# A decoder layer on eight cores: transfers, attention and GLA tiles of the first block in another order

## The edit

The list of the first block is written anew. The tiles of the second block's `x` are issued ahead of it, but wait for the last chunk of the input projection. All eight attention halves stand between the projections, each `sc` at least one step before its `pv`, and the probabilities `PT` have two buffers, so the exponentials of a half wait for the `pv` of two halves before. The `ot` and `op` of a GLA tile stand behind the `o` of the next one. Casts of the feed-forward weights are put in from step 20 on and after every fifth step (before: from step 8, after every third and later fourth), and behind the first block after every third step instead of every second. The first half of `w_out` is issued right behind the input chunks; its second half (`WOF`) and two rows of `LNC` are issued by ScalarE's queue at the third `q` instead of by SyncE behind eight stores of `wi_s`; two more rows of `LNC` come behind the ninth store. The scaling into `W_OUT` moves from the first `ot` to the last `rg`.

```diff
-    steps = [step for step, _ in front_steps(0)][:12]
-    steps += [("xl", 1, j) for j in range(4)] if nblk > 1 else []
-    steps += e("sc0", "qg0", "qg1", "pv0", "sc1", "kg0", "kg1", "pv1", "sc2", "vg0", "pv2", "vg1", "sc3", "rg0", "pv3", "rg1")
-    steps += e("sc4", "kt0", "am0", "pv4") + n0("ln", 0) + [("sc", 0, 5), ("o", 0, 0)] + n0("m0", 0) + [("pv", 0, 5), ("og", 0, 0)]
-    steps += e("sc6", "kt1", "am1", "ot0", "pv6", "op0", "n10", "sc7") + [("o", 0, 1)] + e("m10", "pv7", "og1", "c10")
-    steps += e("kt2", "am2", "ot1", "op1", "n11", "t10") + [("o", 0, 2)] + e("m11", "og2", "c11")
-    steps += e("kt3", "am3", "ot2", "op2", "n12", "t11") + [("o", 0, 3)] + e("m12", "og3", "c12")
-    steps += e("ot3", "op3", "n13", "t12", "m13", "c13", "t13")
+    steps = [("xl", 1, j) for j in range(4)] if nblk > 1 else []
+    steps += [step for step, _ in front_steps(0)][:12]
+    steps += e("sc0", "qg0", "sc1", "qg1", "pv0", "sc2", "kg0", "pv1", "sc3", "kg1", "pv2", "sc4", "vg0", "pv3", "sc5", "vg1", "pv4")
+    steps += n0("ln", 0) + e("sc6", "rg0", "pv5") + n0("m0", 0) + e("sc7", "kt0", "am0", "rg1", "pv6") + [("o", 0, 0)]
+    steps += e("kt1", "am1", "og0", "pv7", "ot0") + [("o", 0, 1)] + e("kt2", "am2", "og1", "op0", "n10", "ot1") + [("o", 0, 2)]
+    steps += e("kt3", "am3", "og2", "m10", "op1", "c10", "n11", "ot2") + [("o", 0, 3)] + e("og3", "m11", "op2", "t10", "c11", "n12")
+    steps += e("ot3", "m12", "op3", "t11", "c12", "n13", "t12", "m13", "c13", "t13")
     for n, step in enumerate(steps):
         order.append(step)
-        if n >= 8 and n % (3 if n < 24 else 4) == 0:
+        if n >= 20 and n % 5 == 0:
...
-        if casts and n and n % 2 == 0:
+        if casts and n and n % 3 == 0:
...
-        PT = sb("PT", [128, 2, TB], BF16)
+        PT = [sb(f"PT{i}", [128, 2, TB], BF16) for i in range(2)]
...
                 elif kind == "xl":
+                    if b == 1:
+                        on.wait_ge(m_wc[NWI - 1], 16)
...
-                    if kept == 8:
-                        for k in range(4):
-                            sp.dma_start(out=WOF[k][:], in_=w_out[1, :, k * 1024:(k + 1) * 1024]).then_inc(m_wof, 16)
-                        for k in range(2, 6):
-                            sp.dma_start(out=LNC[:, k, :], in_=lnv[k].partition_broadcast(128)).then_inc(m_lnc, 16)
+                    if kept == NWI:
+                        for k in range(4, 6):
+                            sp.dma_start(out=LNC[:, k, :], in_=lnv[k].partition_broadcast(128)).then_inc(m_ln2, 16)
...
-                elif kind == "qg" and b == 0 and i == 0:
-                    pool.dma_start(out=W_OUT[:, 0:4, :].rearrange("p k n -> p (k n)"), in_=w_out[0]).then_inc(m_wout, 16)
...
                         cast_in(2 * i + 2)
+                        if i == 3:
+                            pool.dma_start(out=W_OUT[:, 0:4, :].rearrange("p k n -> p (k n)"), in_=w_out[0]).then_inc(m_wout, 16)
...
                 elif kind == "q":
+                    if b == 0 and i == 2:
+                        for m in range(4):
+                            act.dma_start(out=WOF[m][:], in_=w_out[1, :, m * 1024:(m + 1) * 1024]).then_inc(m_wof, 16)
+                        for m in range(2, 4):
+                            act.dma_start(out=LNC[:, m, :], in_=lnv[m].partition_broadcast(128)).then_inc(m_lnc, 16)
...
                 elif kind == "rg":
...
+                    if T == 1:
+                        on.wait_ge(m_wof, 64)
+                        act.mul(out=C32[:, C_GN:C_GN + 1], in_=C32[:, C_GN:C_GN + 1], mul=0.5).then_inc(a_set, 1)
+                        on.wait_ge(a_set, 3)
+                        for k in range(4):
+                            act.activation(out=W_OUT[:, 4 + k, :], in_=WOF[k][:], func=AF.Identity,
+                                           scale=C32[:, C_GN:C_GN + 1]).then_inc(a_set, 1)
...
                 elif kind == "ot":
-                    if T == 0:
-                        on.wait_ge(m_wof, 64)
...
                 elif kind == "sc":
-                    on.wait_ge(p_pv, n)
-                    act.activation(out=PT[:, 0, :], in_=PB[bk[0]][:, :], func=AF.Exp).then_inc(a_pt, 1)
+                    on.wait_ge(p_pv, n - 1)
+                    act.activation(out=PT[k][:, 0, :], in_=PB[bk[0]][:, :], func=AF.Exp).then_inc(a_pt, 1)
```

More of the change, by code:

```diff
@@ L338, in build @@
         sem = lambda n: es.enter_context(nc.semaphore(n))
-        m_ln0, m_lnc, m_c16, m_c32, m_wg2, m_aug, m_btok, m_wgl, m_wout, m_wof = (
-            sem(n) for n in ("m_ln0", "m_lnc", "m_c16", "m_c32", "m_wg2", "m_aug", "m_btok", "m_wgl", "m_wout", "m_wof"))
+        m_ln0, m_lnc, m_c16, m_c32, m_wg2, m_aug, m_btok, m_wgl, m_wout, m_wof, m_ln2 = (
+            sem(n) for n in ("m_ln0", "m_lnc", "m_c16", "m_c32", "m_wg2", "m_aug", "m_btok", "m_wgl", "m_wout", "m_wof", "m_ln2"))
         m_x = [sem(f"m_x{i}") for i in range(12)]
@@ L493, in _ @@
                         on.wait_ge(a_pt, n0 + t + 1)
-                        v = PT[:, t, :].rearrange("p (g q) -> p g q", g=4)
+                        v = PT[n % 2][:, t, :].rearrange("p (g q) -> p g q", g=4)
                         pool.tensor_tensor(out=v, in0=v, in1=m.unsqueeze(1).broadcast_to([128, 4, 128]),
@@ L736, in _ @@
                         o, gc = pb[:, g * 65:(g + 1) * 65], slice(g * 128, (g + 1) * 128)
-                        pe.matmul(o, lhsT=PT[:, 0, gc], rhs=VS[:, j + 1, k, :], start=True, stop=False)
+                        pe.matmul(o, lhsT=PT[k][:, 0, gc], rhs=VS[:, j + 1, k, :], start=True, stop=False)
                         if t > 0:
-                            pe.matmul(o, lhsT=PT[:, 1, gc], rhs=VS[:, j, k, :], start=False, stop=False)
+                            pe.matmul(o, lhsT=PT[k][:, 1, gc], rhs=VS[:, j, k, :], start=False, stop=False)
                         ins = pe.matmul(o, lhsT=PTM[:, k, gc], rhs=VM[:, k, :], start=False, stop=True)
@@ L909, in _ @@
                     on.wait_ge(p_sc, ns + 1)
-                    on.wait_ge(p_pv, n)
-                    act.activation(out=PT[:, 0, :], in_=PB[bk[0]][:, :], func=AF.Exp).then_inc(a_pt, 1)
+                    on.wait_ge(p_pv, n - 1)
+                    act.activation(out=PT[k][:, 0, :], in_=PB[bk[0]][:, :], func=AF.Exp).then_inc(a_pt, 1)
                     if t > 0:
                         on.wait_ge(p_sc, ns + 2)
-                        act.activation(out=PT[:, 1, :], in_=PB[bk[1]][:, :], func=AF.Exp).then_inc(a_pt, 1)
+                        act.activation(out=PT[k][:, 1, :], in_=PB[bk[1]][:, :], func=AF.Exp).then_inc(a_pt, 1)
                     on.wait_ge(p_sc, ns + (3 if t > 0 else 2))
@@ L985, in _ @@
                     else:
-                        on.wait_ge(m_lnc, 64)
+                        on.wait_ge(m_lnc, 32)
                         on.wait_ge(d_h1, 2 * T + 2)
                         if kind == "n2":
+                            on.wait_ge(m_ln2, 32)
                             on.wait_ge(d_hr, 8 * b + 5 + i)
```

## What the kernel has to compute

```python
def hybrid_mixer(h, w_in, b_in, w_gate_lr2, b_gate_lr2, sinks, gla_norm_g, w_out):
    proj = jnp.einsum('bld,de->ble', h, w_in) + b_in
    q_s, k_s, v_s, q_g, k_g, v_g, r_g, g_lr = jnp.split(proj, cuts, axis=-1)
    o_s = sliding_window_gqa(q_s, k_s, v_s, sinks)        # window 128, 16 meta tokens, ALiBi, sinks
    log_g = jax.nn.log_sigmoid(g_lr @ w_gate_lr2 + b_gate_lr2) / 16
    o_g = chunked_gla(q_g, k_g, v_g, log_g)               # S_t = diag(exp(log_g_t)) S_{t-1} + k_t^T v_t
    o_g = rms_norm(o_g, gla_norm_g) * jax.nn.silu(r_g)
    return jnp.einsum('ble,ed->bld', jnp.concatenate([o_s, o_g], axis=-1), w_out)

def swiglu(h, w_gate, w_up, w_down):
    return (jax.nn.silu(h @ w_gate) * (h @ w_up)) @ w_down

h = layer_norm(jnp.concatenate([meta, x], axis=1), ln_in_g, ln_in_b)
h = layer_norm(ALPHA * h + hybrid_mixer(h, ...), ln1_g, ln1_b)
h = layer_norm(ALPHA * h + swiglu(h, ...), ln2_g, ln2_b)
return h[:, N_META:]
```

## Where the time went without the edit

| | us |
|---|---|
| time before, median of 3 runs | 1766.37 (1765.06 to 1767.57) |
| the profiled execution, its own time | 1765.64 |
| its span, slowest core (all cores 1758.1 to 1764.1) | 1764.1 |
| PE busy (matmul) | 1531.3 (87%) |
| PE busy in the first 300 us (sum of its windows) | 159.0 |
| DMA share in the windows from 20 to 160 us and from 220 to 280 us | 0.87 to 1.15 |
| DMA share in the windows from 160 to 220 us | 0.55 to 0.58 |
| DVE busy | 964.3 (55%) |
| ACT busy | 553.3 (31%) |
| POOL busy | 388.1 (22%) |
| granted TensorE clock, mean of the slowest core | 0.96 |

### One profiled run, no edit

How to read it: one execution, slowest core, us unless ns; L and a number is a source line. 1 busy time by engine, 2 the same in 40 slices (tenths; PEclk the granted TensorE clock), 3 DMA queues, 4 the chain that set the end, 5 groups by cost and what they waited for, 6 DMA issues and landing times.

```text
span 1764.1 us, 27148 instructions; the slowest of 8 cores (1758.1 to 1764.1 us)
## 1 busy us (share of the span) xinstructions
PE 1531.3 (87%) x9154; PEld 786.2 (45%) x9154; DVE 964.3 (55%) x1669; ACT 553.3 (31%) x1046; POOL 388.1 (22%) x367
## 2 busy tenths in 40 slices
PE   1933576999998999999998999999998999999996
PEld 1521234444554446444554446444554446444442
DVE  5243342565646565565646565565646565561734
ACT  2422231333423323333423323332433333331110
POOL 3132120331113211331113211331113211330101
PEclk9966787999999999999999999999999999999998
DMA  9997698323552246323552236323552234223542
GB/s 209 172 156 175 86 139 202 114 85 109 170 188 89 95 128 212 123 84 113 174 180 96 94 127 218 113 84 120 172 180 92 89 136 175 103 85 120 190 157 106
DMA packets 62344, 240.77 MB, mean 136 GB/s; under 512 B 7481, under 2 KB 7769, under 8 KB 61551
## 3 DMA queue, kind: packets, MB, share of 16 engines
q1 hardware_dynamic: 54962, 199.14, 34.0%
q0 software_dynamic: 7248, 39.88, 12.9%
HBM read 240.60 MB, written 38.80 MB: 158 GB/s over the span
## 4 chain that ended last, share of the span: by engine, by line
PE 70%; DVE 12%; issue 8%; DMA 3%; ACT 2%; POOL 2%; another core or an unknown queue 1%; DVEq 1%; SPq 0%; POOLq 0%; ACTq 0%
PE PB L534 47%; PE PB L766 16%; DMA WS<-wi_s 3%; DVE OGB L1096 2%; DVE LNS L932 1%; PE PB L558 1%; DVE LNS L933 1%; DVE TOK L1142 1%; DVE AT L1128 1%; ACT SGF L922 1%; DVE TOK L1115 1%; DVE SGF L1120 1%; DVE U L1080 1%; PE PB L721 1%
## 5 line engine op out<-in xcount | busy, mean ns | idle before, releaser
L534 PE MATMUL PB<-HT,WS 128*128 128x512 bf16 x3392 | 787.7, 384 | 24.6 <-DMA WS<-wi_s 16.3
L534 PEld LDWEIGHTS PB<-HT,WS 128*128 128x128 bf16 x3392 | 321.0, 99 | 400.3 <-issue 62.4
L766 PE MATMUL PB<-WS,AT 128*128 128x512 bf16 x1328 | 306.1, 381 | 22.1 <-DVE TOK L1142 11.3
L478 POOL TENSOR_TENSOR LNS<-LNS,C 128x1 f32<-128x1 f32 (+1 forms) x97 | 141.5, 1459 | 827.6 <-DVE LNS L937 827.4
L1120 DVE SCALAR_TENSOR_TENSOR SGF<-SGF,PB 128x512 f32<-128x512 f32 x176 | 120.8, 686 | 265.9 <-ACT SGF L922 265.9
L495 POOL TENSOR_TENSOR PT<-PT,C 128x512 bf16<-128x512 bf16 x126 | 164.1, 1316 | 416.9 <-ACT PT L911 406.8
L922 ACT ACTIVATE SGF<-PB 128x512 f32<-128x512 f32 x176 | 104.9, 596 | 409.3 <-PE PB L534 302.4
L766 PEld LDWEIGHTS PB<-WS,AT 128*128 128x128 bf16 x1328 | 127.2, 98 | 174.4 <-issue 37.2
L946 DVE SCALAR_TENSOR_TENSOR TOK<-TOK,LNS,LNC 128x1024 f32<-128x1024 f32 x96 | 138.6, 1443 | 25.3 <-POOL LNS L478 25.0
L534 PE MATMUL PB<-W_OUT,OT 128*128 128x512 bf16 x512 | 123.5, 397 | 32.8 <-ACT OT L904 32.8
L806 ACT ACTIVATE HT<-PB 128x1024 bf16<-128x1024 bf16 x64 | 65.5, 1023 | 220.4 <-PE PB L558 220.4
(11 more groups left out here) (136 smaller groups left out, 1367.6 us busy)
## 6 DMA issues: line engine op xcount, KB each, us to landing
WS<-gu_s SPq DMA_DIRECT2D x176, 512.0 KB, 3.5
WS<-wd_s SPq DMA_DIRECT2D x88, 512.0 KB, 3.2
WS<-wi_s SPq DMA_DIRECT2D x63, 512.0 KB, 4.0
TOK<-x SPq DMA_DIRECT2D x32, 512.0 KB, 8.9
out<-TOK POOLq DMA_DIRECT2D x32, 512.0 KB, 3.8
gu_s<-w_gu POOLq DMA_DIRECT2D x22, 512.0 KB, 13.5
wd_s<-w_fd POOLq DMA_DIRECT2D x11, 512.0 KB, 27.5
LNC<-lnv SPq DMA_DIRECT2D x6, 512.0 KB, 39.7
```

Of the source, the lines that this page charges most:

```text
L478: pool.tensor_tensor(out=L[:, 14:15], in0=L[:, 14:15], in1=C32[0:L.shape[0], C_NH:C_NH + 1], op=ALU.pow).then_inc(g_rs, 1)
L534: ins = pe.matmul(o, lhsT=l, rhs=r, start=(idx == 0), stop=(idx == n - 1))
L766: ins = pe.matmul(PB[own + j][:, :], lhsT=AT[:, fc, j * 128:(j + 1) * 128], rhs=W[:, w0:w0 + 512], start=(fc == 0), stop=(fc == NFC - 1))
```

## Expected

Waits and transfers, not TensorE, were taken to bound the first block; later blocks are TensorE-bound and keep their time. 28 + 22 - 6 - 2 = 42 us, so 1766 - 42 = 1724 us, between 1696 and 1750.

## Timing with the edit

The kernel now needs 0.7% less time.

The changed kernel takes 1754.7 us (median of 4 runs, 1753.5 to 1755.5) against 1767.0 us before: ratio 0.993, 95% interval 0.9913 to 0.9947, so 12.3 us faster. Forecast were 1724 us and a range of 1696 to 1750.

A forecast was written before the change was run, and what follows sets the result against it.

The forecast's parts named there:

- The size of the first block: Start to feed-forward network: 28 us for wait and scaling, 22 for overlapped tiles, less 6 for attention halves: 44 us shorter.
- the vanished wait and scaling: ScalarE at the second half of W_OUT: 24.4 us waiting for its fp32 source, about 4 us scaling; these 28 us go.
- overlapped tiles: Four GLA tiles of the first block, output projections 17 us apart, should take 11 to 12 us each, saving about 22.
- attention halves moved forward: Masks cost POOL 2.26 us per half; two or three will not hide between the projections: 6 us back.
- Where that size comes from: The 28 us at the W_OUT scaling should go with its source issued early and scaled between the projections.
- That stall comes earlier but stays about as long: Second block's weight loads, holding TensorE 45.5 us from 240.1 us: stall moves earlier at like length, only 2 us given back.
- The slack: From 160 to 220 us, 0.44 of the stretch or 26 us of idle transfers, can be used for the casts left over.
- The way to a slower kernel: ScalarE's six transfers at the third query projection hold it, source wait stops it, contended load grows: about 1790 us; slower 0.05.

## Looking back

### Why the prediction was wrong

The main cause of the small gain: the first block got 40.0 us shorter, but 19 of the 33 casts of feed-forward weights were then still to be issued (11 before), they held back the loads of the second block, and 28 us were lost again, so that 12.3 us were left. With each cast cut to 16 of its 128 rows and the rest of the order kept, the changed kernel took 1711.9 instead of 1754.7 us; with only the eleven down-projection casts put off until the attention tiles of the second block it took 1721.0 us.

- **The size of the first block: right.** The sum had 28 us for the vanished wait and scaling, 22 for overlapped tiles, less 6 for attention halves moved forward: 44 us. The feed-forward network starts at 172.8 instead of 212.8 us, 40.0 us. The first output projection starts 18.2 us earlier (126.0 against 144.2) where 28 - 6 = 22 were forecast, and from there to the feed-forward network it takes 46.8 us in the place of 68.6, 21.8 us less, where 22 were forecast. Overlapped tiles were put at 11 to 12 us each; the output projections stand 10.5 us apart (157.45 - 125.99, by three), before 17.7.
- **Where that size comes from: partly wrong.** The 28 us were put down to the early source and scaling. That part alone in the kernel before brought the feed-forward network forward by 4.7 us: issued at 54.5 us among casts, the source still came 15.9 us too late. With each cast cut to 16 rows, and the source issued by SyncE as before, the kernel before scaled at 110.9 instead of 138.8 us without a wait, and its first output projection moved from 144.2 to 116.7 us, 27.5 us. So the wait was worth what the sum said, but casts caused it, and the changed kernel got rid of it by fewer casts ahead of it together with the early issue: with the old cast cadence put back, it waits 8.7 to 12.5 us for its source again on three of the eight cores. It then starts the feed-forward network some 15 us later (median of the cores; 5 to 23), on the slowest core behind a wait of 14.6 us for its first weights. With small casts in both kernels the new order is worth 11 us at that point (median of the cores 15), and its first output projection comes 7 to 11 us later than the old order's, so the 6 us for the halves moved forward were somewhat low.
- **The step that failed: "That stall comes earlier but stays about as long ... I let only 2 us be given back".** It gave back 28. The stage from the feed-forward network to the second block's projections grew from 73.0 to 93.2 us, and the one behind it from 97.0 to 104.7; the one load wait of 45.5 us became two of 44.5 and 16.1, and a third of 23.5 came behind them. The prediction had itself counted seven more casts, and had the engines' share near 1 in that window, yet charged them nothing. Eight more than before were left. Four joined the burst ahead of the projections, in which the engines get through one cast per 5.2 us; against the same two kernels with small casts, these four cost 17.5 of the 20.2 us. Four came later, three of them right ahead of a load of a gate/up weight that took 23.5 us; with the old cadence no cast was issued there and the same load took 3.9 us. That wait cost far less than its length, as its stage grew by 7.7 us.
- **The slack: wrong.** 26 us of idle transfer time from 160 to 220 us were to absorb the rest. GpSimd issues casts only as it passes its own steps in the list, and the new list has fewer there: seven casts from 120 to 180 us. The share is 0.52 to 0.56 there, so the slack moved and stayed half empty. Filling it with the old cadence gained some 4 us only, because the casts then hold up the first gate/up weights; the projections start at the same time (median of the cores 265.1 against 265.5 us). The order of casts moves the wait; what removes it is keeping casts away from urgent loads.
- **The way to a slower kernel: did not happen as put.** ScalarE's six issues took 3.6 us in all, and the scaling found its source landed. The second half of that sentence, a contended load that grows by seven casts, is what happened, and belonged in the sum.

### What to carry to other kernels

Before crediting a vanished wait, add up the transfers that have to be through by the next point where a load is urgent, and see whether the change gives them less time: a shorter stage in front of a saturated queue only makes the wait behind it longer. Fix the place of background casts by what they collide with: in both orders, putting off the eleven that were needed last gained more than the whole rewrite of the first block (30 to 34 and some 20 us against 12). Measure such a kernel by the starts of a few milestones in the chain, since lengths of waits neither add up nor tell what their removal is worth.

### What the runs showed of the hardware

A 512 KB load that lands in 3.2 us with no cast in flight took 62 to 63 us when issued in a burst of casts from DRAM to DRAM, and loads issued from 202.6 to 223.7 us all landed between 265.7 and 271.0 us, when the burst was through; the engines got through one cast, 1 MB read and 0.5 MB written, per 5.2 us. The packets tell why. From 198 to 220 us in the changed kernel (queue, packets, MB written, share of the 16 engines' time; q0 has GpSimd's casts, q1 SyncE's loads):

```profile
q0 software_dynamic: 158, 2.59, 104.2%
q1 hardware_dynamic: 148, 0.54, 9.9%
```

Both queues got through about as many packets, but a packet of the casts took 2.3 us on average (1.042 x 16 x 22 / 158) and one of the loads 0.24 us. The averages count the tiny packets in; of those with data the casts have 79 of 32 KB, 4.6 us each, and the loads 132 of 4 KB. So between two large packets of a cast an engine gets less than two of a load through, and the loads together moved 0.54 MB in 22 us, about one load. The landings go by that step: the loads issued at 186.7, 197.0 and 202.6 us land at 219.9, 241.5 and 265.7 us, and those behind them at 268.1, 269.7 and 271.0 us, when no cast is left. The Trainium skill, "DMA: Bandwidth & Descriptors", section "Queues, rings and completion order", says that each engine takes the rings it has work for in turn, a packet at a time. The trace agrees, counted in packets of the profile, 158 against 148: the turns are about even and the time is not. From 286 to 290 us, with no cast in flight, the loads have

```profile
q1 hardware_dynamic: 304, 1.07, 73.2%
```

or 0.15 us a packet. A load's packet was thus some 1.5 times as long in the burst (0.24 us), while the loads took up to twenty times as long. So it is the packets of the casts between them, and not slower memory, that hold the loads in the main. What bounds a packet of a cast no run here shows.

The low granted clock is part of the price of a wait: it is 0.66 in the changed kernel from 220 to 240 us, a mean of its two levels of 1.2 and 2.4 GHz, while TensorE mostly waited from 197 us on; the windows from 240 to 280 us have 0.67 and 0.73, and 1.00 is back only in the one from 280 us on. The 160 matmuls that then start at 266.0 us take 23.4 us there, against 20.9 us with the down-projection casts put off.
